# Layer norm statistics on token columns, and a last norm applied on transposed tiles, in a two-layer fp32 transformer step

**Profiler page.** One profiled execution on the slowest core, in us unless ns is written; L12 is line 12 of the kernel. 1 busy time (PEld: TensorE's weight loads), 2 busy tenths in 40 slices (PEclk: granted clock), 3 DMA queues, 4 the chain that ended last, 5 costly groups with the idle time before them and its releaser, 6 DMA issues.

```text
span 1932.2 us, 29375 instructions
## 1 busy us (share of the span) xinstructions
PE 1695.9 (88%) x11552; PEld 1549.0 (80%) x11552; DVE 977.4 (51%) x1734; ACT 598.1 (31%) x921; POOL 229.5 (12%) x217
## 2 busy tenths in 40 slices
PE   5797997969999999999598637899969999999992
PEld 2695444959999999999598107899969999999992
DVE  0436675698652674265953890132683232232357
ACT  2214665244321321133533023232253212211224
POOL 0000122232441153130020020000000000000000
PEclk9797998979999999999795778999979999999996
DMA  7531663412442443243186565332203222221201
GB/s 257 88 100 38 220 223 93 100 33 70 137 120 81 136 131 101 78 120 109 33 216 155 176 198 155 89 88 87 77 12 94 81 77 77 65 84 48 84 25 55
DMA packets 272671, 203.30 MB, mean 105 GB/s; under 512 B 30584, under 2 KB 238576, under 8 KB 272560
## 3 DMA queue, kind: packets, MB, share of 16 engines
q1 hardware_dynamic: 238752, 162.19, 28.4%
q10 hardware_dynamic: 27312, 23.93, 4.2%
q0 software_dynamic: 6496, 15.61, 3.0%
HBM read 177.05 MB, written 24.64 MB: 104 GB/s over the span
## 4 chain that ended last, share of the span: by engine, by line
PE 71%; DVE 10%; DMA 10%; SPq 2%; POOL 2%; issue 2%; ACT 2%; ACTq 1%; DVEq 0%; POOLq 0%
PE PS L465 61%; DMA RAW<-in_w_ada 7%; PE PS L540 3%; PE PS L1620 2%; DVE WL L435 1%; SPq L413 1%; DVE X L788 1%; PE PS L1641 1%; DVE RSTD L911 1%; DVE X L797 1%; PE PS L1517 1%; DVE ACC L793 1%; POOL MT L575 1%; DMA TOEP<-k_scratch 1%; DVE X L917 1%
## 5 line engine op out<-in xcount | busy, mean ns | idle before, releaser
L465 PE MATMUL PS<-XH,WH 128*128 128x320 f32 x2112 | 489.1, 313 | 53.7 <-DVE XL L966 37.3
L465 PE MATMUL PS<-XL,WH 128*128 128x320 f32 x2112 | 486.0, 311 | 0.0
L465 PE MATMUL PS<-XH,WL 128*128 128x320 f32 x2112 | 485.6, 311 | 0.0
L465 PEld LDWEIGHTS PS<-XH,WH 128*128 128x128 f32 x2112 | 357.0, 190 | 56.5 <-issue 54.5
L430 ACT ACTIVATE WH<-RAW 128x1024 fp32r<-128x1024 f32 x188 | 198.4, 1058 | 539.8 <-PE PS L465 525.6
L465 PEld LDWEIGHTS PS<-XL,WH 128*128 128x128 f32 x2112 | 357.2, 190 | 0.0
L465 PEld LDWEIGHTS PS<-XH,WL 128*128 128x128 f32 x2112 | 357.0, 190 | 0.0
L670 DVE TENSOR_TENSOR HT<-PS,GT 128x640 f32<-128x640 f32 x52 | 42.8, 824 | 423.0 <-PE PS L465 418.5
L435 DVE TENSOR_TENSOR WL<-RAW,WH 128x1024 fp32r<-128x1024 f32 x188 | 243.6, 1318 | 9.5 <-ACT WH L430 8.4
L465 PE MATMUL PS<-HH,WH 128*128 128x320 f32 x832 | 190.9, 310 | 0.0
L465 PE MATMUL PS<-HL,WH 128*128 128x320 f32 x832 | 189.8, 309 | 0.0
(11 more groups left out here) (244 smaller groups left out, 1742.2 us busy)
## 6 DMA issues: line engine op xcount, KB each, us to landing
RAW<-in_ffn_w SPq DMA_DIRECT2D x120, 512.0 KB
RAW<-in_w_ada SPq DMA_DIRECT2D x96, 512.0 KB
c_scratch<-G ACTq DMA_DIRECT2D x32, 256.0 KB, 3.5
b_scratch<-BP ACTq DMA_DIRECT2D x16, 512.0 KB, 2.6
BT<-b_scratch POOLq DMA_DIRECT2D x8, 1024.0 KB, 5.3
RAW<-in_ssm_w_glu SPq DMA_DIRECT2D x16, 512.0 KB
CPL<-c_scratch SPq DMA_DIRECT2D x8, 1024.0 KB, 5.1
RAW<-in_ffn_w SPq DMA_DIRECT2D x16, 384.0 KB
```

What stands on the lines that cost most here:

```text
L465: ins = nc.tensor.matmul(PS[:, 2 * u + h, 0:HALF], w[:, u, k, :], m[:, k, HALF * h:HALF * h + HALF], start=start, stop=stop)
```

**Old kernel.**

| what | before |
|---|---|
| time, median of 3 runs | 1935.76 us (1925.47 to 1936.94) |
| profiled execution, own time | 1933.95 us |
| its span | 1932.2 us |
| PE busy | 1695.9 us (88%) |
| DVE busy | 977.4 us (51%) |
| ACT busy | 598.1 us (31%) |
| PE waiting for DVE ACC L793 in front of the mean matmuls, L623 | 18.5 us in 4 waits, longest 7.6 |
| PE waiting for DVE XL L966 in front of the next stage, L465 | 37.3 us in 3 waits, longest 13.0 |
| PE waiting for ACT X L945 in front of the last transposes, L1786 | 22.5 us in 1 wait |
| mean granted PE clock, 1840 to 1870 us | 1.00 |
| mean granted PE clock, 1893 to 1932 us | 0.63 |

**Task.**

```python
def layer_norm(x, g, b):
    xf = x.astype(jnp.float32)
    mu = jnp.mean(xf, -1, keepdims=True)
    var = jnp.mean(jnp.square(xf - mu), -1, keepdims=True)
    return ((xf - mu) * lax.rsqrt(var + LN_EPS) * g + b).astype(x.dtype)

def modulate(x, shift, scale):
    return x * (1 + scale) + shift

def swiglu(h, w1, w3, w2):
    return (jax.nn.silu(h @ w1) * (h @ w3)) @ w2

def trunk_layer(x, mods, mixer, ln_g, ln_b, w1, w3, w2):
    sh1, sc1, g1, sh2, sc2, g2 = mods
    out, extra = mixer(modulate(x, sh1, sc1))
    x = layer_norm(DN_ALPHA * x + g1 * out, ln_g[0], ln_b[0])
    x = layer_norm(DN_ALPHA * x + g2 * swiglu(modulate(x, sh2, sc2), w1, w3, w2), ln_g[1], ln_b[1])
    return x, extra
```

**Change tried.** The sums over features are now formed with the data as the stationary operand and one column of the constant matrix as the moving one, so that mean and mean square come out as 128 tokens by 5 columns (NS). Variance, root, reciprocal and its correction are computed on these 5 columns. For the first three norms, five matmuls of a broadcast NS column with the identity spread the mean over the partitions, and five more the reciprocal root; ScalarE copies each from PSUM, and the first scaled tile reads PSUM itself. The last norm is applied behind the transposes, on tiles of 128 tokens by 1024 features, with gain and offset rows loaded by two DMAs; the stores follow the token order of the tile, in pieces on two queues. In the first turn of stages that are not paced, panels 0 and 1 are finished before panels 2 and 3 start, each of which is done whole. The order of VectorE's work in the second turn before a norm is changed, and the low split of slot 3 is moved behind the second scaled tile of the norm. A part of the state-space preparation moves behind the first tile of the first norm and to other PSUM banks.

```diff
             else:
-                for u in range(SLOTS):
+                for u in range(2):
                     split_panel(base + u)
                     for k in range(held):
                         if u == 0:
...
                         pe_item(pe, ITEM_AT[name, 0], 4)
                         item_in[2] = item_in[3] = ITEM_AT[name, 0]
             for u in range(SLOTS):
-                for k in range(held, kt):
+                whole = u >= 2 and not paced
+                if whole:
+                    split_panel(base + u)
+                for k in range(0 if whole else held, kt):
                     if u == 0:
                         pe.wait_ge(ready, count + k + 1)
                     ins = tile(u, k)
                 ins.then_inc(pe_done, 1)
...
                     for k in range(kt):
                         ins = tile(u, k)
-                        if normed and u == 1 and k == 1:
+                        if normed and u == 0 and k == kt // 2:
                             pe_pivot(pe, norm_after.index(base + 8))
...
         def pe_norm(pe, q):
             if q == 0:
                 pe.wait_ge(ssm_a, 7)
+            bank = 0 if q < 3 else 6
             pe.wait_ge(ln_sum, 2 * q + 2)
-            for h in range(2):
-                ins = nc.tensor.matmul(PS[:, h, 0:HALF], MEANW[:, :], ACC[:, HALF * h:HALF * h + HALF],
-                                       start=True, stop=True)
+            for b in range(5):
+                ins = nc.tensor.matmul(PS[:, bank, b:b + 1], ACC[:, P * b:P * b + P], MEANW[:, 0:1], start=True, stop=True)
             ins.then_inc(ln_mean, 1)
             pe.wait_ge(ln_sqsum, 7 * q + 7)
-            for h in range(2):
-                ins = nc.tensor.matmul(PS[:, 2 + h, 0:HALF], MEANW[:, :], squares(q)[:, 2, HALF * h:HALF * h + HALF],
-                                       start=True, stop=True)
+            for b in range(5):
+                ins = nc.tensor.matmul(PS[:, bank + 1, b:b + 1], squares(q)[:, 2, P * b:P * b + P], MEANW[:, 0:1], start=True, stop=True)
             ins.then_inc(ln_ms, 1)
+            if q == 3:
+                return
+            for row, at, ready in ((0, 1024, ln_s), (3, 2048, ln_rs)):
+                pe.wait_ge(ready, q + 1)
+                for b in range(5):
+                    ins = nc.tensor.matmul(PSF[:, at + P * b:at + P * b + P], NS[:, row, b:b + 1].to_broadcast([P, P]), IDENT[:, :],
+                                           start=True, stop=True)
+                ins.then_inc(ln_wide, 1)
+            pe.wait_ge(ln_m, 2 * q + 2)
...
             for k in range(SLOTS):
                 residual(k)
-                if k == 1:
+                if k == 0:
                     v.wait_ge(psum_free, base + 1)
                     v_link(v.tensor_copy(ACC[:, :], X[:, 0, :]))
-                if k > 1:
-                    v_link(add_to_sum(k - 1))
-                if k == 3:
-                    add_to_sum(3).then_inc(ln_sum, 1)
+                elif k < 3:
+                    v_link(add_to_sum(k))
+                else:
+                    add_to_sum(k).then_inc(ln_sum, 1)
                 split_lo(base + k + SLOTS, k)
-            residual(4)
-            split(0)
             v.wait_ge(ln_mean, 2 * q + 1)
             v.tensor_scalar(by_half(PIVOT[:, :]), halves(4), 2.0, None, ALU.mult).then_inc(ln_pivot, 1)
             v.wait_ge(ln_pivot, q + 1)
+            for k in range(5):
+                center(k)
             v_link(v.scalar_tensor_tensor(out=ACC[:, :], in0=PIVOT[:, :], scalar=-4.0, in1=ACC[:, :], op0=ALU.mult, op1=ALU.add))
-            for k in range(6):
-                center(k)
+            v.wait_ge(ln_cent, KT * q + 5)
+            residual(4)
+            v_link(add_to_sum(4))
+            split(0)
+            center(5)
+            add_square(1)
+            add_square(2)
             v.wait_ge(ln_cent, KT * q + 6)
             residual(5)
-            v_link(add_to_sum(4))
             v_link(add_to_sum(5))
             split(1)
             center(6)
-            add_square(1)
-            add_square(2)
+            add_square(3)
+            add_square(4)
             v.wait_ge(ln_cent, KT * q + 7)
             residual(6)
             v_link(add_to_sum(6))
-            split(2)
             center(7)
-            add_square(3)
-            add_square(4)
             add_square(5)
+            add_square(6)
             v.wait_ge(ln_cent, KT * q + 8)
             residual(7)
             add_to_sum(7).then_inc(ln_sum, 1)
-            add_square(6)
             add_square(7)
-            split(3)
+            split(2)
...
         def dve_norm(q):
             v = nc.vector
+            bank = 0 if q < 3 else 6
+            s = lambda i: NS[:, i, :]
+            v.wait_ge(ln_mean, 2 * q + 2)
+            v.tensor_copy(s(0), PS[:, bank, 0:5]).then_inc(ln_s, 1)
+            v.wait_ge(ln_s, q + 1)
+            v_link(v.tensor_tensor(s(1), s(0), s(0), ALU.mult))
             v.wait_ge(ln_ms, q + 1)
-            v.wait_ge(ln_msq, q + 1)
-            v.scalar_tensor_tensor(out=by_half(RT[:, :]), in0=halves(2), scalar=LN_EPS / ALPHA ** 2,
-                                   in1=by_half(STD[:, :]), op0=ALU.add, op1=ALU.subtract).then_inc(ln_var, 1)
-            v.wait_ge(ln_m, q + 1)
-            for k in range(2):
-                dve_norm_center(q, k)
+            v.scalar_tensor_tensor(out=s(2), in0=PS[:, bank + 1, 0:5], scalar=LN_EPS / ALPHA ** 2, in1=s(1),
+                                   op0=ALU.add, op1=ALU.subtract).then_inc(ln_var, 1)
+            if q < 3:
+                v.wait_ge(ln_m, 2 * q + 1)
+                dve_norm_center(q, 0)
             v.wait_ge(ln_std, q + 1)
-            v_link(v.reciprocal(RSTD[:, :], STD[:, :]))
-            v_link(v.tensor_tensor(RT[:, :], RT[:, :], RSTD[:, :], ALU.mult))
-            v_link(v.tensor_tensor(RT[:, :], RT[:, :], RSTD[:, :], ALU.mult))
-            v_link(v.scalar_tensor_tensor(out=RSTD[:, :], in0=RT[:, :], scalar=3.0, in1=RSTD[:, :], op0=ALU.subtract, op1=ALU.mult))
+            v_link(v.reciprocal(s(3), s(4)))
+            v_link(v.tensor_tensor(s(5), s(2), s(3), ALU.mult))
+            v_link(v.tensor_tensor(s(5), s(5), s(3), ALU.mult))
+            v.scalar_tensor_tensor(out=s(3), in0=s(5), scalar=3.0, in1=s(3), op0=ALU.subtract, op1=ALU.mult).then_inc(ln_rs, 1)
+            if q < 3:
+                dve_norm_center(q, 1)
...
+                v.wait_ge(ln_wide, 2 * q + 2)
+            else:
+                v.wait_ge(ln_m, 2 * q + 2)
             v.scalar_tensor_tensor(out=YT[:, k % 2, :], in0=X[:, k, :], scalar=PV1[:, 2 * MODQ + KT * q + k:2 * MODQ + KT * q + k + 1],
-                                   in1=RSTD[:, :], op0=ALU.mult, op1=ALU.mult).then_inc(ln_y, 1)
...
         def act_norm(q):
             a = nc.scalar
-            a.wait_ge(ln_mean, 2 * q + 2)
-            a.activation(by_half(STD[:, :]), halves(0), ACT.Square).then_inc(ln_msq, 1)
-            a.activation(by_half(ACC[:, :]), halves(0), ACT.Copy).then_inc(ln_m, 1)
             a.wait_ge(ln_var, q + 1)
-            a.activation(STD[:, :], RT[:, :], ACT.Sqrt).then_inc(ln_std, 1)
+            a.activation(NS[:, 4, :], NS[:, 2, :], ACT.Sqrt).then_inc(ln_std, 1)
+            if q == 3:
+                return
+            a.wait_ge(ln_wide, 2 * q + 1)
+            a.activation(ACC[:, :], PSF[:, 1024:1024 + TOK], ACT.Copy).then_inc(ln_m, 1)
...
+                if k == 0:
+                    split_lo(norm_after[q] + 3, 3)
             v.wait_ge(ln_x, KT * q + KT)
...
                 ins.then_inc(xh_ready, 1)
+                if k == 0:
+                    a.activation(RSTD[:, :], PSF[:, 2048:2048 + TOK], ACT.Copy).then_inc(ln_m, 1)
                 act_norm_shift(q, k)
+                if q == 0 and k == 0:
+                    act_ssm_start(2)
 
...
+        def dve_out(v):
+            v.wait_ge(ln_rs, 4)
+            v.wait_ge(gains_in, 32)
+            v_link(v.tensor_scalar(NS[:, 3, :], NS[:, 3, :], -0.5, None, ALU.mult))
             for b in range(5):
-                a.wait_ge(out_t, 2 * b + 1)
-                if b >= 2:
-                    a.wait_ge(out_dma[b % 2], 16 * (b // 2))
-                a.activation(OUTN[:, b % 2, 0:512], PS[:, 2 * (b % 4), :], ACT.Copy).then_inc(out_a, 1)
-
-        def dve_out(v):
+                v.wait_ge(out_t, b + 1)
+                at = 1024 * (b % 4)
+                v.scalar_tensor_tensor(out=OUTN[:, b, :], in0=PSF[:, at:at + D], scalar=NS[:, 0, b:b + 1], in1=GAIN[:, :],
+                                       op0=ALU.subtract, op1=ALU.mult).then_inc(out_a, 1)
+                v.wait_ge(out_a, b + 1)
+                v.scalar_tensor_tensor(out=OUTN[:, b, :], in0=OUTN[:, b, :], scalar=NS[:, 3, b:b + 1], in1=OFFSET[:, :],
+                                       op0=ALU.mult, op1=ALU.add).then_inc(out_v, 1)
+
+        def out_pieces(b):
+            pieces, i = [], P * b
+            while i < P * b + P:
+                t, c = divmod(i, NCHUNK)
```

(116 more changed lines are left out.)

**Estimate beforehand.** TensorE works through 88% of the span, but in the four norms it is nearly idle and VectorE bounds the path. Inner norms 6 us plus last norm 18 us give 24 us less: 1912 us, range 1903 to 1925.

**Effect.** The kernel now needs 1.2% less time.

| | before | after |
|---|---|---|
| time, median of 4 runs | 1936.35 us (1925.47 to 1936.96) | 1909.92 us (1907.9 to 1913.95) |
| profiled execution, own time | 1933.95 us | 1910.98 us |
| its span | 1932.2 us | 1909.2 us |
| PE busy | 1695.9 us (88%) | 1708.8 us (90%) |
| DVE busy | 977.4 us | 953.8 us |

The ratio of the times is 0.9876, with a 95% interval of 0.9842 to 0.991: 1.2% faster.

A forecast was written before the change was run, and what follows sets the result against it.

The forecast's parts named there:

- the forecast of about 2 us each: Three inner norms: narrow statistics, late split and smaller VectorE backlog together gain net 2 us a norm, 6 us together.
- The way from the mean to the first scaled tile: Inner norms: four matmul batches of 2 to 3.4 us, a ScalarE copy and one centring take 10.5 to 13.5 us.
- The late split of slot 3: Inner norms: the low split follows the second scale and the paced stage waits for all four splits; 2.1 us given back.
- Panels 0 and 1 ending early remove VectorE's backlog before the mean: Ahead of the norms: the wait for the mean, 18.5 us over four norms, falls to about 2.2 us each.
- Last norm: the total: Last norm: its end comes 26 to 28 us after the last panel, against 44 before, 18 us less.
- The 24 transposes: Last norm: transposes at 0.25 us each begin while VectorE adds the last panel, some 6 us.
- Two batches: Last norm: two batches of tiny matmuls for the statistics take 5.5 us.
- Small operations: Last norm: small operations take 1 us.
- The ten VectorE operations: Last norm: ten VectorE operations of an estimated 1.28 us each take 13 us.
- that price: End of the last norm: a store takes 2.6 us.
- The rest of the kernel: Outside the norms: the rest of the first turns keeps TensorE's work as it is.

**Why the prediction was right, and where its terms were off.**

The prediction said 1912 us, 24 us less, 18 of them from the last norm and 6 from the three inner ones. Measured were 1909.92 us, and in the traces 18.9 and 5.1 us.

**The main cause.** The kernel became faster because the last norm is applied behind the transposes, with one token on each partition. With this tail alone put back to scaling and shifting eight feature tiles first, the kernel took 1926.42 us, and the time from the last product matmul to the end was 42.6 us instead of 25.4. Of the 18.9 us gained there against the kernel before, the traces show: 1.5 us less until the mean, which is the new order of work's (with this order alone the mean started 3.67 us after the last product, in the full change 3.68, before 5.15); 8.0 us less from the mean to the first operation that applies the norm (4.9 against 12.9 us), since mean and reciprocal root are per-partition scalars there and need neither the reciprocal over 640 columns and the centring of before nor a spread by matmuls; 10.5 us less from there to the last VectorE operation (12.7 against 23.1 us), since ten operations of 1.28 us replace scale, centre and shift passes, transposes and copies one behind the other; and 1.0 us more from the last operation to the end. Part of this needs the transposes to start while VectorE still sums: with them moved behind the statistics the end came 4.4 us later. Part of the 10.5 us can be the five output buffers in place of two: before, the 40 transposes had ended at 1925.88, and the last copy, 0.70 us long, ended only at 1929.03, after a wait for a store to free its buffer. By these rows the buffers are worth at most some 2.4 us, an estimate; no run changed them alone.

**Inner norms: the forecast of about 2 us each.** The sum was near (2.3, 2.2 and 0.6 us, 5.1 in place of 6), its terms in part. The way from the mean to the first scaled tile was put at 10.5 to 13.5 us against 13.84 before, and took 12.41, 11.74 and 10.58 us after wo, down02 and wout. The late split of slot 3 was priced at 2.1 us given back; with the split alone moved back ahead of the statistics, the stages behind two of the norms started 2.06 and 1.68 us earlier. Behind the first norm it made no difference, as a ScalarE copy of the state-space preparation held the first matmul there, which the change itself had moved to that place; the prediction had no term for that wait. So narrow statistics and late split cancel: after down02, 17.59 us passed from the mean to the next product in place of 17.65, and all of the 2.2 us gained there came from the shorter wait for the mean. With the statistics of these three norms put back to full width and the split ahead of them, the three stretches took 63.8 us, the same as in the change (that kernel took 1918.84 us as a whole, because of other stages, for a reason that stays open). And with the order of work alone changed, and everything else as before, the three inner stretches were 22.3, 23.1 and 18.5 us, against 22.7, 23.0 and 18.1 in the full change.

**The failed step: "Panels 0 and 1 ending early remove VectorE's backlog before the mean", with about 2.2 us a norm left.** From the last product to the mean, 18.5 us passed in the four norms before and 16.3 us after, where some 9 were forecast. (TensorE's own wait for VectorE is 12.9 us after, since in the last norm transposes fill the rest.) After down02, 5.44 us stayed. Here is the second turn of that stage on VectorE, with TensorE's last product matmuls, in the timeline of the kernel after:

```profile
902.11 0.82 DVE L837 TENSOR_SCALAR PIVOT<-PS 128x640 f32<-128x640 f32 x1 [1.47 <-PE PS L623]
902.96 3.77 DVE L814 TENSOR_TENSOR X<-X,PIVOT 128x640 f32<-128x640 f32 x5
906.65 0.82 DVE L841 SCALAR_TENSOR_TENSOR ACC<-PIVOT,ACC 128x640 f32<-128x640 f32 x1
907.50 1.14 DVE L805 SCALAR_TENSOR_TENSOR X<-PS,MODS,X 128x128 f32<-128x128 f32 x3
...
913.08 1.13 DVE L805 SCALAR_TENSOR_TENSOR X<-PS,MODS,X 128x128 f32<-128x128 f32 x3
...
918.64 1.13 DVE L805 SCALAR_TENSOR_TENSOR X<-PS,MODS,X 128x128 f32<-128x128 f32 x3
...
919.21 0.46 PE L470 MATMUL PS<-HH,WL 128*128 128x320 f32 x2
...
923.07 1.13 DVE L805 SCALAR_TENSOR_TENSOR X<-PS,MODS,X 128x128 f32<-128x128 f32 x3
924.24 0.82 DVE L810 TENSOR_TENSOR ACC<-ACC,X 128x640 f32<-128x640 f32 x1
```

VectorE was idle for 1.47 us until the pivot came (before, it was busy from 896.0 us to the mean without a break), so that no backlog of the first turn was left: to this point the step was right. The pivot, the centring of five tiles and the correction of the sum (902.11 to 907.47) then stand ahead of the first panel of the second turn. TensorE makes a panel of six k tiles in 5.3 us (36 matmuls, and two start every 0.29 us); counted back from its last product at 919.67, an estimate, it had finished that panel at 903.9, and VectorE took it up at 907.50, 3.6 us late. Its work for a panel took 5.6, 5.6 and 4.4 us from start to start, about as long as TensorE's, so that this debt stayed: it took up the last panel at 923.07, 3.4 us late, and its residual and its sum make the 5.44 us full. This is read from the timeline; no run moved the pivot's work. After wo the wait for the sum even rose, from 3.40 to 4.86 us, while the wait for the squares behind it fell from 3.41 to 0.53 us: GpSimd's work, beside which VectorE is slower there (below), began at 388.5 instead of 395.2 us and so met VectorE ahead of its last panel. After wout, with eight k tiles a panel, there was no backlog before (2.28 us, both times), and the prediction had spread an average of four unlike waits over it.

**Last norm: the total was near (26 to 28 us forecast, 25.42 measured) by terms that in part cancel.** The forecast's terms add up to 28.1 us, and its gain of 18 us goes with the lower end. The 24 transposes, put at 6 us, took 3.03 us and were off the path: up to the mean 3.7 us passed, set by VectorE's sum, for which TensorE still waited 0.31 us. Two batches, put at 5.5, took 3.3. Both terms had been priced near the lower clock, but TensorE held a granted clock of 1.00 through these transposes and the mean, and of the two batches only the mean squares ran at 0.50. Small operations took 1.5 us instead of 1. The ten VectorE operations took 12.7 us against 13. From the end of the last one to the end of the span 4.2 us passed, not 2.6: that price was for the landing of one store.

**The rest of the kernel.** It was expected to stay as it is, and did, 1820.0 us against 1819.0, within what executions differ by.

**What to carry to other kernels.**

Statistics over the partition axis must be spread over the partitions before they can be applied, either as full-width results of a constant matrix, with every later operation at full width, or narrow and by further matmuls: if the data are to be transposed anyway, apply a norm behind the transposes, where its statistics are per-partition scalars. Making a long operation narrow saves only what is left after the matmuls, copies and hand-overs that carry the narrow result in and out; here 8.0 us where nothing had to be spread, 2.1 us where it had, and of these only 0.1 reached the next stage, since the moved split took up the rest. When work is moved off one path, look at what the next stage waits for as a whole (here all four splits), not only at the operand that was the last to come before; and count an average wait out into its single ones before a term is built on it.

**What the runs showed of the hardware.**

**Short matmuls are paid by the weight load and the clock.** Five fp32 matmuls with one moving column run as ten passes. The windows view of the kernel after shows both levels (window: its length, then busy us and count of PE, PEld, DVE, ACT, POOL, the granted clock, DMA share, GB/s):

```profile
1887.50:1888.70 1.20, 1.20 (x11) 1.20 (x12) 0.67 (x1) 0.00 (x0) 0.00 (x0) 1.00 0.07 14
1889.00:1890.70 1.70, 1.70 (x9) 1.67 (x8) 0.14 (x1) 0.00 (x0) 0.00 (x0) 0.50 0.00 0
925.20:927.30 2.10, 2.10 (x11) 2.10 (x11) 1.76 (x2) 0.00 (x0) 0.00 (x0) 0.50 0.01 4
```

At a granted clock of 1.00 (2.4 GHz) a batch of ten took 1.28 us, at 0.50 (1.2 GHz) 2.29 us, and the second of these batches fell to 0.50 although it followed the first at once. In the kernel before, a mean formed in four passes of 320 columns took 1.24 us at the higher level (the pivot's) and 2.50 us at the lower one (that of the whole sum): 320 columns in four passes cost as much as one column in ten. The Trainium skill, TensorE: Matmul & The Clock Gate, section LDWEIGHTS, says that a load's time goes by its columns, 128 here, and gives columns / 1.2 in ns; an estimate from it is 107 ns a load. The trace shows 128 ns from pass to pass at the higher clock and 229 ns at the lower, so that here the granted clock counts as well as the columns.

**GpSimd slows VectorE operations with two SBUF inputs.** After wo, with GpSimd on tensor-tensor work of the state-space preparation (timeline of the kernel after):

```profile
393.50 5.47 DVE L820 TENSOR_TENSOR SQA<-SQA 128x640 f32<-128x640 f32 x2
395.46 2.83 POOL L1455 TENSOR_TENSOR BB<-BB,BW 128x1024 f32<-128x1024 f32 x1
...
400.84 2.81 POOL L1457 TENSOR_TENSOR BB<-BB,BW 128x1024 f32<-128x1024 f32 x1
401.36 2.96 DVE L820 TENSOR_TENSOR SQA<-SQA 128x640 f32<-128x640 f32 x1
```

The same VectorE operation takes 0.82 us elsewhere and up to 2.96 us here. The Trainium skill, Advanced Engine Details and Errata, section GPSIMD Details, says that GpSimd shares a read and a write interface with VectorE, in conflict with VectorE instructions that have two SBUF inputs; the trace agrees. The residual operations, which read PSUM and X, kept their 1.12 to 1.14 us (three together) beside it. No run took GpSimd's work away, so that this made the wait after wo longer is read from the trace and not shown by an experiment.
